# Compression of cached pages from set-out columns, sample scores on 64-column tiles, an earlier rounding in FFN2

## The chip, the cores and the metric

The kernel runs on one core of a Trainium2 chip. The metric is the device time of one launch in microseconds (us); the profile gives the span of the instructions, and the time of a run lies about 2 us above it.

## What is computed

One step of a decoder layer for 512 prompt tokens and 8 samples of 8 new tokens, all in float32. The tokens pass a first feed-forward layer (FFN1), a mixer of sparse attention and a state-space scan, and a second feed-forward layer (FFN2), each between norms. Two parts matter here. Cached keys and values are compressed in blocks of 64 rows, and the queries score compressed blocks, selected blocks and a window; and each FFN is a SwiGLU.

```python
def compress_blocks(kv_blocks, cmp_pe, w_cmp):
    out = jnp.einsum('bnlhcd,lcde->bnhce', kv_blocks, w_cmp, preferred_element_type=jnp.float32)
    return out + jnp.einsum('lcd,lcde->ce', cmp_pe, w_cmp, preferred_element_type=jnp.float32)

def swiglu(x, w_in, w_out):
    gate, up = jnp.split(x @ w_in, 2, axis=-1)
    return (jax.nn.silu(gate) * up) @ w_out

    s_c = jnp.einsum('btkgd,bnkd->bkgtn', q, kc) * scale + head_bias(c_dist)      # compressed blocks
    s_s = jnp.einsum('btkgd,btknld->btkgnl', q, k_sel) * scale + bias             # selected blocks
    s_w = jnp.einsum('btkgd,bskd->bkgts', q, wkv[..., 0, :]) * scale + bias       # window
```

Here b = 8 samples, t = 8, k = 4 key-value heads, g = 4 query heads on each, d = e = 64, l = 64 rows of a block, h = 4, c = 2 (key and value). A sample has 8 cached pages of 128 rows, 64 pages in all, named by a page table. The model width is 1,024, the FFN's inner width 2,816.

## The kernel before, in words

Work is cut into blocks of instructions, with a barrier between; each block holds a stream for PE, DVE, ACT, POOL and SP, tied by semaphores. SP and ACT also issue DMAs, each on a queue of its own, in the order of their streams.

**setup (L243)** compresses the 64 pages. SP and ACT first load tables, the tokens and the weights `wd` (L277 and after), then pages (`load_pages`), each 256 KB as 128 partitions of 512 floats (h, c, d); the pages lie side by side in `pg`. Ten pages go out on each queue before a wait on the turned tokens and norm gains (`s_xt`, `s_g`), 22 after it. Between, ACT sends the bias tables to scratch (L321 to L323, counted by `s_scr`). PE takes pages in three lots: 16 pages with 64 columns (a column is a block's half-page and head), 24 with 96, 24 with 97, the last column being `cmp_pe`. For each lot, c and d, four matmuls (L401) take 64 rows of weights and 64 rows of pages; the moving operand is one (c, d) of all columns of the lot, read from `pg` with a stride of P = 128 floats:

```python
rhs = bass.AP(rows.tensor, rows.offset + c0 * P + c * 64 + d + odd, [rows.ap[0], [P, n]])
m = pe.matmul(PS[col:col + 64, 2 + 2 * c + half, c0:c0 + n], wd[r, c * HD + d + odd, :], rhs, ...)
```

A lot is 256 such matmuls; the trace counts each matmul of plain float32 as two, so 512 pairs of a matmul and a weight load. `mm[c]` counts finished lots. DVE adds the crossed halves of each c after the third lot (L453 to L460). The first norm runs beside: ACT squares eight slices (`Norm.square`, L507), which wait for `s_scr`, as they overwrite the rows the scratch tables come from; DVE adds them (`Norm.add`, L514), PE sums over partitions (`Norm.total`, L519), ACT takes the root (L541, L543). ACT then rounds x to its high part (L347) and DVE takes the low part (L451). SP's last step, after the first lot, loads the first weights of FFN1.

**ffn (L605)** has 22 chunks of 128 inner columns, two sides (gate and up) each. A float32 weight is split into a rounded high part (ACT, `round_piece`, L752) and a low part (DVE, `rest_of_piece`, L813); PE makes three passes of 128x128 weights on 2 x 288 tokens (L492): high by high, low by high, high by low. In FFN2 (`tail` not None) chunk 0 goes slice by slice with the norm of the sub-layer before; PE sums the squares (L531), ACT takes the root of the norm (`take_root`, L541, L543), and only in the loop over chunks comes `round_piece(0, 1)`, then DVE's `rest_of_piece(0, 1)` after the first gating (L844).

**attend_prompt (L1779)** loads the compression weights again in 4 slices of 16 d for each half (`load_cmp`, L901) and compresses the prompt's blocks (L1891): 32 stationary columns against 128 contiguous moving ones.

**attend_sample (L2339)** goes through the eight samples. SP loads 8 pages and a window (1 MB) into one of three slots; sample b + 3 is loaded after the output of b (`S["ov"]`). POOL copies the keys out of the rows (L2428), PE turns them (L2459), ACT and DVE bring them back. `scores(b)` then multiplies the queries with them: 4 matmuls of 512 columns for pages, by half (two) and pair of heads p (two), 2 for the window, 2 for new keys:

```python
for half in range(2):
    for p in range(2):
        m = pe.matmul(PS[:, 1 + half, :], qbd[:, b, p, :], kt[:, p, 512 * half:512 * half + 512], start=(p == 0), stop=(p == 1))
```

`qbd` holds the queries of 16 heads x 8 tokens as 128 columns; those that don't belong to pair p are zero, so the two matmuls of p are added up. L2522 does the same for the compressed blocks of all samples at the start. `values(b)` turns the weights (L2490) and multiplies the values, on column tiles of 32 (L2498, L2508, L2515). PE's order is scores(b), values(b - 1), keys(b + 1).

Of the kernel before, what the change touches and what calls it, by code (L numbers as in the profile page):

```python
# [105 lines left out]
def known(i):  # L106

    return isinstance(i, int)
# [24 lines left out]
def build(nc, io, out):  # L133
    with ExitStack() as ctx:
# [108 lines left out]
        def setup(nrm, pages, x, ahead):  # L243


            FIRST, MIDDLE = 24, 40
            pg = at(0, ALL_PAGES * 512 + P)
            o = ALL_PAGES * 512 + P
            NCOL = N_KV * ALL_PAGES + 1
            lots = [(N_KV * FIRST, N_KV * (MIDDLE - FIRST)), (0, N_KV * FIRST), (N_KV * MIDDLE, NCOL - N_KV * MIDDLE)]  # L250
            wd = at(o, 2 * HD, HD)
            s_pe, s_w, s_cross = (sem("cp_" + n) for n in ("pe", "w", "cross"))
            ld_p = [sem(f"cp_pages{s}") for s in range(3)]
            lot_pages = [MIDDLE - FIRST, FIRST, ALL_PAGES - MIDDLE]
            mm = [sem(f"cp_mm{s}") for s in range(2)]
# [4 lines left out]
            def load_pages(eng, lot, first, count):  # L260
                with eng.Fori(0, count) as j:
                    page = eng.value_load(page_sb[0:1, bass.ds(j + first, 1)], min_val=0, max_val=N_POOL - 1)
                    eng.dma_start(pg[:, bass.ds((j + first) * 512, 512)],
                                  cache[bass.ds(page, 1), :, :].rearrange("a p n -> (a p) n")).then_inc(ld_p[lot], 16)
# [7 lines left out]
            assert FIRST * 512 >= 8760 + LEN_R + LEN_W + LEN_F + 8  # L272
# [6 lines left out]
            with nc.Block() as block:  # L279
                @block.sync  # L280
                def _(sp):
# [6 lines left out]
                    for i in range(4):  # L288
                        sp.dma_start(xnat[:, i, :], io["x_prompt"][0, i * P:(i + 1) * P, :]).then_inc(ld_x, 16)
                    sp.dma_start(xnat[0:NS, 4, :], io["x_sample"].rearrange("b t d -> (b t) d")).then_inc(ld_x, 16)  # L290
                    for j in range(8):
                        sp.dma_start(wd[0:64, 16 * j:16 * j + 16, :], kh[:, 16 * j:16 * j + 16, :]).then_inc(s_w, 16)

                    sp.wait_ge(s_page, 16)
                    load_pages(sp, 0, FIRST, 8)
                    load_pages(sp, 2, MIDDLE, 2)
                    sp.wait_ge(s_xt, 10)
                    sp.wait_ge(s_g, 2)
                    load_pages(sp, 1, 0, 12)
                    load_pages(sp, 2, MIDDLE + 2, 10)  # L300
# [4 lines left out]
                def _(act):  # L305
                    with nc.allow_non_contiguous_dma(reason="rows of 256 bytes; small vectors spread over partitions"):
# [5 lines left out]
                        for j in range(8):  # L312
                            act.dma_start(wd[64:P, 16 * j:16 * j + 16, :], kh[:, 16 * j:16 * j + 16, :]).then_inc(s_w, 16)
# [28 lines left out]
                    for k in range(KD):  # L342
                        nrm.square(act, k)
# [2567 lines left out]
```

## Time and profile before

| | |
|---|---|
| median of 3 runs | 1925.14 us (1922.84 to 1927.01) |
| the profiled execution | 1925.21 us, span 1923.1 us |
| mean granted clock of TensorE | 0.957 |
| PE busy | 1771.6 us (92%), 15,035 matmuls |
| DVE, ACT, POOL busy | 792.8 us (41%), 603.1 us (31%), 99.9 us (5%) |

A line of the timeline is the start in us, the busy time in us, the engine, the line of the kernel, the operation, the tiles (written <- read), the stationary tile (for PE) and the shape, and how many instructions it puts together; in brackets stands the idle time before it and what ended it. PEld is TensorE's weight load, SPq and ACTq are DMA issues. The granted clock is the share of TensorE's full speed. setup is the stretch from 0 to 131 us, the samples' attention that from 1196 to 1331, and the second chunk of FFN2 begins at 1486.87.

### The profile page before, as it was taken

What the parts mean: (1) busy time and instruction counts of PE and PEld (TensorE: products, weight loads), DVE (VectorE), ACT (ScalarE), POOL (GpSimd) and SP (SyncE); (2) the same over time, 40 slices, a digit from 0 to 9 for tenths busy, and PEclk for the clock granted to TensorE, in tenths of its full rate; (3) what the DMA queues carried; (4) which work ended last, traced back from release to release, by engine and by line L of the source; (5) the groups of instructions that cost most, each with busy time, mean ns of one, the idle gap of its engine ahead of it and who ended that gap; (6) DMA issues with size and microseconds to landing.
All of it is one profiled execution on the core that took longest, in us unless ns stands there. A gap on an engine that the chain in (4) does not pass through costs nothing. (4 is left out here: it accounts for less than half of the span.)

```text
span 1923.1 us, 36353 instructions
## 1 busy us (share of the span) xinstructions
PE 1771.6 (92%) x15035; PEld 1671.3 (87%) x15035; DVE 792.8 (41%) x1464; ACT 603.1 (31%) x963; POOL 99.9 (5%) x125
## 2 busy tenths in 40 slices
PE   4899999999979999999969998887996999999997
PEld 3789999999979999997748887656996999999996
DVE  3124343432234125745555665434425344443223
ACT  0123222221124212225346665334325222222122
POOL 0000000000000000101200001341000000000000
PEclk8899999999989999998879999898998999999998
DMA  9703444343221343222251003664311222223321
GB/s 291 245 26 121 147 152 155 111 115 91 75 64 45 94 107 85 77 54 64 84 144 46 23 1 88 190 206 129 98 57 33 80 84 80 84 81 93 91 75 49
DMA packets 257905, 189.15 MB, mean 98 GB/s; under 512 B 29892, under 2 KB 228032, under 8 KB 257635
## 3 DMA queue, kind: packets, MB, share of 16 engines
q1 hardware_dynamic: 249032, 173.43, 31.0%
q10 hardware_dynamic: 8764, 14.18, 2.4%
q8 instruction: 79, 1.29, 0.3%
q14 instruction: 30, 0.25, 0.0%
HBM read 176.14 MB, written 24.81 MB: 104 GB/s over the span
## 5 line engine op out<-in xcount | busy, mean ns | idle before, releaser
L492 PE MATMUL PS<-f_x_h,f_w_h 128*128 128x288 f32 x1408 | 305.8, 299 | 20.0 <-DVE f_w_l L813 12.1
L492 PE MATMUL PS<-f_x_l,f_w_h 128*128 128x288 f32 x1408 | 303.5, 297 | 0.0
L492 PE MATMUL PS<-f_x_h,f_w_l 128*128 128x288 f32 x1408 | 303.3, 297 | 0.0
L492 PEld LDWEIGHTS PS<-f_x_h,f_w_h 128*128 128x128 f32 x1408 | 229.4, 190 | 22.5 <-DVE f_w_l L813 13.3
L492 PEld LDWEIGHTS PS<-f_x_l,f_w_h 128*128 128x128 f32 x1408 | 228.8, 190 | 0.0
L492 PEld LDWEIGHTS PS<-f_x_h,f_w_l 128*128 128x128 f32 x1408 | 228.7, 190 | 0.0
L752 ACT CAST f_w_h<-f_raw 128x1024 fp32r<-128x1024 f32 x88 | 92.1, 1048 | 419.5 <-PE PS L492 342.4
L492 PE MATMUL PS<-f_h_h,f_out_w_h 128*128 128x288 f32 x704 | 150.8, 296 | 0.0
L492 PE MATMUL PS<-f_h_h,f_out_w_l 128*128 128x288 f32 x704 | 150.7, 296 | 0.0
L492 PE MATMUL PS<-f_h_l,f_out_w_h 128*128 128x288 f32 x704 | 150.6, 295 | 0.0
L809 DVE TENSOR_TENSOR f_out_w_l<-f_out_raw,f_out_w_h 128x1408 fp32r<-128x1408 f32 x32 | 52.0, 1625 | 187.8 <-ACT f_out_w_h L746 187.8
L813 DVE TENSOR_TENSOR f_w_l<-f_raw,f_w_h 128x1024 fp32r<-128x1024 f32 x88 | 107.7, 1225 | 44.5 <-ACT f_w_h L752 44.5
L492 PEld LDWEIGHTS PS<-f_h_h,f_out_w_h 128*128 128x128 f32 x704 | 113.4, 189 | 0.0
L492 PEld LDWEIGHTS PS<-f_h_l,f_out_w_h 128*128 128x128 f32 x704 | 113.2, 188 | 0.0
L492 PEld LDWEIGHTS PS<-f_h_h,f_out_w_l 128*128 128x128 f32 x704 | 112.8, 188 | 0.0
L746 ACT CAST f_out_w_h<-f_out_raw 128x1408 fp32r<-128x1408 f32 x32 | 43.9, 1371 | 178.9 <-PE PS L492 168.1
L492 PE MATMUL PS<-mk_x_h,mq_w_h 128*128 128x288 f32 x448 | 96.3, 296 | 0.7 <-ACT arena L1119 0.7
L401 PE MATMUL PS<-arena 64*64 64x64 f32 (+2 forms) x1536 | 75.7, 376 | 22.6 <-DMA arena<-in_cache_cmp_kv 15.2
L492 PE MATMUL PS<-mk_x_h,mq_w_l 128*128 128x288 f32 x448 | 96.0, 296 | 0.0
L492 PE MATMUL PS<-mk_x_l,mq_w_h 128*128 128x288 f32 x448 | 95.8, 296 | 0.0
L844 DVE TENSOR_TENSOR f_silu<-PS,norm_rows 128x576 f32<-128x576 f32 x44 | 33.3, 757 | 151.2 <-PE PS L492 143.0
L401 PEld LDWEIGHTS PS<-arena 64*64 64x64 f32 x1536 | 68.7, 169 | 29.2 <-issue 24.8
(404 smaller groups left out, 3087.5 us busy)
## 6 DMA issues: line engine op xcount, KB each, us to landing
f_raw<-in_ffn_w_in SPq DMA_DIRECT2D x88, 512.0 KB, 3.9
f_out_raw<-in_ffn_w_out SPq DMA_DIRECT2D x32, 704.0 KB, 4.5
arena<-in_cache_slc_kv SPq DMA_DIRECT2D x64, 256.0 KB, 3.1
mq_raw<-in_w_in SPq DMA_DIRECT2D x20, 512.0 KB, 3.8
arena<-in_cache_cmp_kv SPq DMA_DIRECT2D x32, 256.0 KB, 14.7
arena<-in_cache_cmp_kv ACTq DMA_DIRECT2D x32, 256.0 KB, 14.9
arena<-in_cache_win_kv SPq DMA_DIRECT2D x8, 1024.0 KB, 7.7
mo_raw<-in_w_out SPq DMA_DIRECT2D x16, 512.0 KB, 3.6
```

The lines of the kernel that those rows point to most:

```text
L401: m = pe.matmul(PS[col:col + 64, 2 + 2 * c + half, c0:c0 + n], wd[r, c * HD + d + odd, :], rhs, start=(d == 0), stop=(d == HD - 2))
L492: m = pe.matmul(PS[:, bank + half, 0:HALF], a[:, wk, :], b[:, xk, half * HALF:(half + 1) * HALF], start=start and j == 0, stop=stop and j ...
L746: act.copy(ow[s].h, pieces.raw[s]).then_inc(o_h[s], 1)
L752: act.copy(ws[side].h, raw[side]).then_inc(s_h[side], 1)
L809: dve.tensor_tensor(ow[s].l, pieces.raw[s], ow[s].h_f32, ALU.subtract).then_inc(o_l[s], 1)
L813: dve.tensor_tensor(ws[side].l, raw[side], ws[side].h_f32, ALU.subtract).then_inc(s_l[side], 1)
L844: dve.tensor_tensor(cut(silu[j]), both(4 * j), cut(rstd[:, :]), ALU.mult).then_inc(s_gate, 1)
```

## The change

setup takes four lots of 16 pages. Pages arrive in eight units of eight, in four places; DVE copies each unit, by c, into `set_out`, where the 64 or 65 columns of one (c, d) are contiguous (the copy reads with a stride of 128 floats). PE waits for these copies (`s_out_of`), the loads of units 4 to 7 for their place, the copies of lot 2 for the first lot's matmuls. DVE makes one add of the norm between copies, ACT's squares move ahead of the small vectors and between page loads, its rounding of x ahead of the root. Weights load in slices of 8 d of both c. FFN2 rounds the first side of chunk 1 ahead of the root. The sample scores go to one half of the columns for each pair. The prompt's compression weights load in 8 slices of 8 d.

```diff
-            lots = [(N_KV * FIRST, N_KV * (MIDDLE - FIRST)), (0, N_KV * FIRST), (N_KV * MIDDLE, NCOL - N_KV * MIDDLE)]
+            LOTS, EIGHT = 4, 8
+            BY_LOT = N_KV * 2 * EIGHT
+            place = [12288, 16384, 28800, 8192]
+            columns = [BY_LOT] * (LOTS - 1) + [BY_LOT + 1]
+            set_out = [at(o, 2, HD, n) for o, n in zip((20608, 0, 20608, 12288), columns)]
...
+            def load_pages(eng, u, first):
+
+                if u >= 4:
+                    eng.wait_ge(s_out_of, 2 * (u - 4) + 2)
+                with eng.Fori(0, 4) as j:
...
@@ ACT
-                    load_pages(act, 1, 12, 12)
-                    load_pages(act, 2, MIDDLE + 14, 10)
+                    load_pages(act, 3, 4)
+                    act.wait_ge(s_scr, 48)
+                    for k in range(KD):
+                        if 3 <= k < 7:
+                            load_pages(act, k + 1, 4)
+                        nrm.square(act, k)
...
+                    act.wait_ge(mm[1], 2)
+                    for k in range(KD):
+                        act.activation(x.h[:, k, :], xT[:, k, :], ACT.Copy, scale=gain(k)).then_inc(s_xh, 1)
...
-                    act.wait_ge(s_scr, 48)
-
-                    for k in range(KD):
-                        nrm.square(act, k)
                     nrm.take_root(act)
-                    act.wait_ge(mm[1], 2)
...
@@ PE
-                        pe.wait_ge(ld_p[lot], 16 * lot_pages[lot])
+                        c0, n = BY_LOT * lot, columns[lot]
                         for c in range(2):
+                            pe.wait_ge(s_out_of, 4 * lot + 3 + c)
...
+                                    m = pe.matmul(PS[col:col + 64, 2 + 2 * c + half, c0:c0 + n], wd[r, c * HD + d + odd, :],
+                                                  set_out[lot][r, c, d + odd, :], start=(d == 0), stop=(d == HD - 2))
...
@@ DVE
-                    for k in range(1, KD):
+
+                    def pages_set_out(u):
+                        lot, first = u // 2, 32 * (u % 2)
+                        dve.wait_ge(ld_p[u % 4], 16 * EIGHT * (u // 4 + 1))
+                        for c in range(2):
+                            if lot == 2:
+                                dve.wait_ge(mm[c], 1)
+                            dve.tensor_copy(set_out[lot][:, c, :, first:first + 32],
+                                            stage[:, place[u % 4]:place[u % 4] + 512 * EIGHT].rearrange("p (m c d) -> p c d m", m=32, c=2)[:, c, :, :]
+                                            ).then_inc(s_out_of, 1)
+
+                    for u in range(6):
+                        pages_set_out(u)
+                        if u < 5:
+                            nrm.add(dve, u + 1)
+                    for k in range(6, KD):
                         nrm.add(dve, k)
+                    dve.wait_ge(s_pe, 32)
+                    dve.wait_ge(s_out_of, 12)
+                    dve.tensor_copy(set_out[3][:, :, :, BY_LOT], pe_row.rearrange("p (c d) -> p c d", c=2)).then_inc(s_pe_set, 1)
+                    for u in range(6, 8):
+                        pages_set_out(u)
+                    dve.wait_ge(s_out_of, 16)
...
@@ FFN2, ACT
                     if tail is not None:
+                        nrm.prime(act, 2)
+                        round_piece(0, 1)
                         nrm.take_root(act, 6, KD)
...
@@ FFN2, DVE
+                    if tail is not None:
+                        rest_of_piece(0, 1)
                     dve.wait_ge(nrm.root, 2)
...
@@ attend_sample, PE
+                    def pair(p):
+
+                        return slice(64 * p, 64 * p + 64)
...
-                                m = pe.matmul(PS[:, 1 + half, :], qbd[:, b, p, :], kt[:, p, 512 * half:512 * half + 512], start=(p == 0), stop=(p == 1))
+                                m = pe.matmul(PS[pair(p), 1 + half, :], qbd[:, b, p, pair(p)], kt[:, p, 512 * half:512 * half + 512], start=True, stop=True)
```

The window, the new keys and the compressed blocks (L2477, L2479, L2522) change in the same way.

## Rows read from the trace of the kernel before

**Rows 1.** setup, L401 alone, in five stretches: PE and PEld busy (instructions), granted clock, DMA share, GB/s

```profile
core 0: us, PE busy (x) PEld busy (x), PEclk, DMA share, GB/s
...
51.00:57.40 6.40, 4.85 (x128) 4.54 (x128) 1.00 1.05 385
57.40:63.70 6.30, 4.83 (x128) 4.53 (x128) 0.73 1.05 386
100.80:121.00 20.20, 20.14 (x370) 17.68 (x374) 1.00 0.01 2
```

**Rows 2.** The timeline of setup

```profile
30.83 0.44 ACTq L323 DMA_DIRECT2D scr_n<-norm_rows  x1
...
44.89 5.13 PE L401 MATMUL PS<-arena 64*64 64x64 f32 x135 [15.18 <-DMA arena<-in_cache_cmp_kv]
51.04 4.85 PE L401 MATMUL PS<-arena 64*64 64x64 f32 x128 [1.02 <-issue]
...
130.06 0.87 DVE L460 TENSOR_TENSOR norm_rows<-norm_rows,PS 64x257 f32<-64x257 f32 x2
```

**Rows 3.** DMA queues and issues of setup, 0 to 145 us (KB each, us from issue to landing)

```profile
q8 instruction: 13, 0.21, 0.6%
...
scr_n<-norm_rows ACTq DMA_DIRECT2D x1, 104.0 KB, 15.3
```

**Rows 4.** The timeline of the samples' attention

```profile
1205.01 3.74 PE L2522 MATMUL PS<-kc_all,arena 128*128 128x16 f32 x32
...
1233.99 1.22 PE L2515 MATMUL PS<-arena 128*32 128x64 f32 x72
...
1238.23 3.67 PE L2469 MATMUL PS<-arena 128*128 128x512 f32 x8
...
1247.19 1.22 PE L2515 MATMUL PS<-arena 128*32 128x64 f32 x72
...
1252.15 1.17 POOL L2428 COPY arena<-arena 128x512 f32<-128x512 f32 x2 [2.46 <-DMA arena<-in_cache_win_kv]
...
1264.30 1.22 PE L2515 MATMUL PS<-arena 128*32 128x64 f32 x72
```

**Rows 5.** The timeline of FFN2's second chunk

```profile
1480.72 1.13 PE L531 MATMUL PS<-norm_rows,sq 128*128 128x288 f32 x4
...
1484.53 1.03 ACT L752 CAST f_w_h<-f_raw 128x1024 fp32r<-128x1024 f32 x1
...
1486.87 0.85 PE L492 MATMUL PS<-f_x_h,f_w_h 128*128 128x288 f32 x2 [5.02 <-DVE f_w_l L813]
...
1489.05 1.22 DVE L813 TENSOR_TENSOR f_w_l<-f_raw,f_w_h 128x1024 fp32r<-128x1024 f32 x1
...
1490.87 0.68 PE L492 MATMUL PS<-f_x_h,f_w_l 128*128 128x288 f32 x2
...
1492.06 0.43 PE L492 MATMUL PS<-f_x_h,f_w_l 128*128 128x288 f32 x2
```

**Rows 6.** DVE's groups of setup, 0 to 145 us, by shape (busy us, mean ns)

```profile
L451 DVE SCALAR_TENSOR_TENSOR f_x_l<-xT,gT,f_x_h 128x576 fp32r<-128x576 f32 x8 | 5.9, 823 | 12.4 <-ACT f_x_h L347 12.4
...
L415 DVE CAST su_hot_r<-arena 33x1664 fp32r<-33x1664 f32 x1 | 1.0, 1010 | 0.0
...
L220 DVE TENSOR_SCALAR norm_rows<-norm_rows,pe_c 128x256 f32<-128x256 f32 x2 | 0.8, 450 | 0.0
...
L217 DVE COPY pe_c<-norm_rows 128x1 f32<-128x1 f32 x2 | 0.2, 146 | 0.0
```

**Rows 7.** The timeline in the prompt's attention: a reduction that hops 32 floats

```profile
1000.16 0.37 DVE L2208 TENSOR_REDUCE arena<-sq 128x32 f32<-128x128 f32 x1
```

**Rows 8.** The timeline: matmuls on tiles of 32 columns, and one line on the whole array

```profile
964.28 1.05 PE L1475 MATMUL PS<-arena 128*32 128x512 f32 x4
...
1003.52 2.33 PE L1891 MATMUL PS<-arena 64*32 64x128 f32 x128 [0.20 <-ACT arena L2051]
...
1010.58 3.35 PE L1891 MATMUL PS<-arena 64*32 64x128 f32 x112 [1.65 <-issue]
...
1235.14 0.66 PE L2459 MATMUL PS<-sq,norm_rows 128*128 128x128 f32 x4
```

More of the change, by code:

```diff
@@ L258, in setup, with load_weights @@
             cache = io["cache_cmp_kv"].rearrange("a n p h c d -> (a n) p (h c d)")
[L260 to L264, printed above, removed]
+            def load_weights(eng, half):
+                for j in range(8):
+                    eng.dma_start(wd[64 * half:64 * half + 64, :, :].rearrange("p (c d) e -> p c d e", c=2)[:, :, 8 * j:8 * j + 8, :],
+                                  kh.rearrange("l (c d) e -> l c d e", c=2)[:, :, 8 * j:8 * j + 8, :]).then_inc(s_w, 16)
+            def load_pages(eng, u, first):
+                if u >= 4:
+                    eng.wait_ge(s_out_of, 2 * (u - 4) + 2)
+                with eng.Fori(0, 4) as j:
+                    page = eng.value_load(page_sb[0:1, bass.ds(j + (EIGHT * u + first), 1)], min_val=0, max_val=N_POOL - 1)
+                    eng.dma_start(stage[:, bass.ds(j * 512 + (place[u % 4] + 512 * first), 512)],
+                                  cache[bass.ds(page, 1), :, :].rearrange("a p n -> (a p) n")).then_inc(ld_p[u % 4], 16)
             xnat = at(0, 5, D_MODEL)
@@ L773, in _ @@
                             final = known(c) and c == KF - 1
-                            if not final:
+                            early_piece = known(c) and c == 0 and tail is not None
+                            if not final and not early_piece:
                                 round_piece(0, c + 1)
-                            else:
+                            if final:
                                 round_out(0, 0)
@@ L844, in _ @@
                             dve.tensor_tensor(cut(silu[j]), both(4 * j), cut(rstd[:, :]), ALU.mult).then_inc(s_gate, 1)
-                            if not final:
+                            early_piece = known(c) and c == 0 and tail is not None
+                            if not final and not early_piece:
                                 rest_of_piece(0, c + 1)
-                            else:
+                            if final:
                                 rest_of_out(0, 0)
@@ L1844, in _ @@
                 def _(sp):
-                    for q in range(2):
+                    for q in range(4):
                         load_cmp(sp, 0, q)
@@ L2521, in _ @@
                         for p in range(2):
-                            m = pe.matmul(PS[:, 6, 16 * b:16 * b + 16], qbd[:, b, p, :], kc_all[:, p, :, 8 * b:8 * b + 8], start=(p == 0), stop=(p == 1))
+                            m = pe.matmul(PS[pair(p), 6, 16 * b:16 * b + 16], qbd[:, b, p, pair(p)], kc_all[:, p, :, 8 * b:8 * b + 8], start=True, stop=True)
                     m.then_inc(S["cs"], 1)
```

71 lines of the change are left out of this document (32 added, 39 removed).

## The prediction

> **What bounds the kernel now.** The page comes first: PE is busy for 92% of the span, so a gain has to come from PE's work or from the little time in which PE stands still. The diff touches four places, and I read the profile at each, since its share of the whole says nothing on a stage of 130 us.
>
> *Setup.* The table of windows, for the compression line L401 alone, gives 128 pairs (a matmul and its weight load) in each stretch of 6.3 to 6.4 us while DMA moves 385 GB/s, at granted clock 1.00 as at 0.73 [rows 1]. So TensorE's clock isn't what limits them. Once the pages have landed, 96 or 97 columns go at 20.14/370 = 54 ns a pair at clock 1.00 [rows 1]; 64 columns took 4.85/128 = 38 ns. That is 0.56 to 0.59 ns a column, and what these forms share is a moving operand read with a stride of 128 floats. The timeline shows PE waiting 15.18 us for pages and starting at 44.89, then, after 135 pairs, a gap of 1.02 put down to "issue" and a stretch of just 128 [rows 2]. 128 pairs are 256 instructions; the instruction queue moved 13 packets, 0.21 MB, 16 KB each, while two data queues kept the engines full [rows 3]. I read the gap as instructions arriving late under load. Setup ends for PE when DVE has crossed the halves, 130.06 + 0.87 = 130.9 [rows 2].
>
> *Samples.* Each turn of the eight-sample pipeline ends with L2515, which starts at 1233.99, 1247.19, 1264.30: turns of 13.2 and 17.1 us in alternation. In the long one POOL waits for the window cache from DMA [rows 4]. In the short one PE is never idle for long: 8 score matmuls of 512 columns take 3.67 us [rows 4], 0.43 each, and the window's four make it 5.2.
>
> *FFN2.* PE stands 5.02 us before 1486.87, released by the DVE subtraction of the second chunk's weights; these were rounded at 1484.53, only after the root of the norm. PE comes back at half clock: three passes start 0.48 us apart around 1490.87 and 0.27 around 1492.06, which are 288-column pairs at 1.2 and 2.4 GHz [rows 5].
>
> **The change, part by part.** *Setup, start.* Pages of the first lot are the same 16, complete at 44.9. New: they must be copied first. The DVE copies alternate with the norm's adds, the first add needs two ACT squares, and those now wait for the scratch tables: issued at 30.83 [rows 2], landed 15.3 us later [rows 3], so 46.1; four more pages of 256 KB ahead of them in the queues, at 385 GB/s, are 2.7 us and make 48.8. Two squares of 0.6 (L752 takes 1.03 for 1,024 columns, these have 576, [rows 5]) and an add of 0.8 (L451's 823 ns for the same shape, [rows 6]) give 50.8. Behind ACT's new wait stand its half of units 4 to 7 with the later squares among them: unit 4 goes out at 50 instead of 45, when its place is copied, and the queues still hold unit 3 by then.
>
> One copy moves 2,048 elements with reads 128 floats apart. No row has that. From below: a contiguous cast of 1,664 takes 1.01 us, so 1.2. From above: a reduction hopping 32 floats, 0.37 us for 128 elements [rows 7], less the 0.15 of a one-element copy, is 1.7 ns each, so 3.7. Nearest is L220, reading every fourth float: (450 - 146)/256 = 1.19 ns, so 2.6 us [rows 6], which I take. PE starts at 50.8 + 2.6 = 53.4, 8.5 us later than now.
>
> *Setup, matmuls.* Four lots of 512 pairs are 16 blocks of 128; 1,536 pairs become 2,048. Contiguous columns: from below, L2515 with 64 columns, 72 in 1.22 us [rows 4], 14 ns each without the 0.2 of a tail, so 1.8; from above, 6.4 as under load today. Nearest is L1891, half rows and contiguous: 128 in 2.33 and 112 in 3.35 [rows 8], mean 3.0; I take 3.1. Lot 0 runs under load: 53.4 + 3.1 (already fetched) + 3 x 6.4 = 75.7, when the pages (eight to a unit, 2.1 MB, 5.5 us; the second unit at 44.9) are nearly in, at 78. Then 12 x 3.1 = 37.2, the norm's total 1.1 (as L531, [rows 5]) and the crossing of c=1, 4 x 0.43 = 1.8: 115.8. Against 130.9: **-15.1**. DVE's data is no bound: the copies of lot 2 wait until lot 0 has left their buffer, and behind them on DVE stand three adds and the rest; seven copies after 75.7, 18.2, and 2.6 of adds give 96.5 (at 3.7 a copy, 104), while the last half-lot begins at 107. Ends of this term: +24.5 (6.4 us throughout) to -24.5 (1.8; then copies to 96.5, eight low parts of x, 6.6, and all crossings, 3.4, end at 106.5).
>
> Runs of 2 KB in place of 4 KB, here and in the prompt's weights: no row separates them. A gain is at most the 4.7 us that lie between L1891's two stretches, 1005.85 to 1010.58 [rows 8]; a loss I exclude, since page rows of 2 KB give 385 GB/s now [rows 1]. I take 0.
>
> *Samples.* Each pair's 64 heads get their own half of the columns. Two matmuls on disjoint column tiles may run together: L1475, 512 columns on quarters, does four in 1.05 us where four of 0.43 would be 1.72, so two at a time [rows 8]. Then the 12 become six: -2.6 us a sample. The compressed scores, 32 in 3.74 us, fall to about 1.5. The short turn goes from 13.2 to 10.6. The long one keeps the load's latency: the load of the third sample ahead goes out only on the output of this one, so two turns keep 17 us of load and shed one 2.6, three times: 7.8. The head sheds 2.2 + 2.6, the first output 2.6; closer loads may give back 1.2: **-14**. Ends: -7.8 (loads set everything) to -23 (8 x 2.6 + 2.2).
>
> Does a change of tile cost anything? L2459 on the whole array starts at 1235.14 [rows 8], before the last 32-column matmul ended at 1233.99 + 1.22 = 1235.21 [rows 4], so I take nothing. The Trainium skill, "TensorEngine Tiling (Array Packing)", Key Properties, says otherwise: changing the tiling mode drains TensorE. The row does not show it; what it would cost is rival G.
>
> *FFN2.* The rounding moves ahead of the root: chunk 0's first side is done some 0.8 before L531 starts at 1480.72, so the weights are rounded by 1481.0 (1.03) and subtracted by 1482.3 (1.22), after L531 ended at 1481.85 [rows 5]. PE starts side 0 4.6 us sooner, and nine groups at half clock return to full, 9 x 0.21 = 1.9. But then side 1 is late: its weights come at 1490.3 today, about 0.9 sooner with one rounding fewer ahead in ACT's queue, so 1489.4, while side 0 ends at 1482.3 + 24 x 0.266 = 1488.7. Side 1 starts at 1489.4, not at 1486.87 + 9 x 0.48 + 15 x 0.266 = 1495.2: **-5.8**. Ends -3 (half clock stays, side 1 no sooner) to -6.9. The root isn't delayed: ACT is free until 1481.9.
>
> *Sum.* The profiled execution took 1925.21, as the median (1925.14): 1925.2 - 15.1 - 14 - 5.8 = **1890.3**.
>
> **Rivals.** *B, slower.* Instructions keep arriving at 6.4 us for 128 pairs after the transfers end. For it: the gap named "issue" falls where 256 instructions end [rows 2], L1891's last stretch begins with one of 1.65 [rows 8], and there are a third more pairs. Against: 370 pairs in 20.2 us without one [rows 1], once DMA was quiet, though at 6.9 us a block that proves little. Setup +24.5: 1925.2 + 24.5 - 19.8 = 1929.9. It decides from about 6.0 us a block, where setup eats the 19.8 of the other parts.
>
> *C, supply no limit.* Blocks at 1.8 once the pages are in: setup -24.5, 1880.9. For it: L2515's pace. Against: L1891's 3.35. The Trainium skill, "Runtime: NRT & Kernel Launch", on instruction fetch, has the crossing of a 16 KB boundary mostly hidden, which is this case; the gaps of 1.0 us under load [rows 2] don't agree with it, those after the transfers would have to.
>
> *D, tiles don't overlap.* Two 64-column tiles run one after the other, and the score change does nothing: 1904.3. For it: no row has 64-column tiles of 512. Against: L1475.
>
> *E, loads set the samples.* Only -7.8: 1896.5. For it: every second turn ends in the DMA wait [rows 4].
>
> *G, tile changes cost.* Each time that PE passes between whole array and half columns it waits until the array is empty. Priced by what four matmuls of 128 columns last beyond their streaming (0.66 us [rows 8], less 0.43 for 512 columns [rows 4]), 0.23 us, and with two or three changes a sample, that is 0.6 a sample, 5 in all: samples -9, 1895.3. The row's overlap speaks against it.
>
> *F, copies dearer than any row,* over 6 us each: 16 of them take setup to where it is now or later, 1905 and up.
>
> **How the numbers follow.** Forecast 57%; C 15; E 8; D 8; G 4; B 5; F 3. C's and the forecast's combinations reach down to 1876, D's up to 1905; beyond lie part of F and B, and C with the samples' best end: 1876 to 1905. About 0.2%, 3.9 us, is what a measurement of this kernel can tell from no change: slower by more is B alone with the worst of F, 5%; within, 3%; faster 92%.
>
> **What would show it.** In the changed profile: L401 starting near 53.5; copies of 2.6 us; blocks of 128 pairs at 3.1 after 78, and the last crossing near 116; gaps "issue" of B's size would prove it. Score matmuls at 0.21 a piece and turns of 10.6 and 17 between L2515's starts; equal spans for two would be D. The wait before FFN2's second chunk under 1 us, a new one of 0.7 before its second side. Wrong above all, and the sum with it: copies above 4 us, or a DMA wait in setup because places free late.

## The result, and the profile after

The changed kernel takes 1906.82 us (median of 6 runs, 1901.67 to 1912.56) against 1924.99 for the kernel before (6 runs): a ratio of 0.990, with a 95% interval of 0.9881 to 0.9919. It is 18.2 us faster, where 34.9 were forecast, and lies above the range. The sign was right, the size was half. The profiled execution took 1905.84, its span 1904.0.

Where did the 19.1 us between the two spans come from? I followed the four places again, lining up the two traces matmul by matmul. First setup, in the timeline of the changed kernel (DVE's copies are now L463, the compression matmuls L410, the crossing L490, FFN1's matmuls L522).

```profile
51.71 3.91 PE L410 MATMUL PS<-arena 64*64 64x64 f32 x136 [21.74 <-DVE arena L463]
...
58.03 3.69 PE L410 MATMUL PS<-arena 64*64 64x64 f32 x128 [2.41 <-issue]
...
64.24 3.35 PE L410 MATMUL PS<-arena 64*64 64x64 f32 x128 [2.51 <-issue]
...
90.94 5.55 PE L410 MATMUL PS<-arena 64*64 64x64 f32 x256 [7.12 <-issue]
...
97.85 2.09 PE L410 MATMUL PS<-arena 64*64 64x64 f32 x128 [1.36 <-issue]
...
101.31 2.09 PE L410 MATMUL PS<-arena 64*64 64x64 f32 x128 [1.36 <-issue]
...
105.31 2.10 PE L410 MATMUL PS<-arena 64*64 64x64 f32 x128 [1.91 <-issue]
...
126.79 0.87 DVE L490 TENSOR_TENSOR norm_rows<-norm_rows,PS 64x257 f32<-64x257 f32 x2
...
130.32 0.85 PE L522 MATMUL PS<-f_x_h,f_w_h 128*128 128x288 f32 x2 [4.49 <-DVE f_w_l L846]
```

The work did what contiguous columns promised: a block of 128 pairs (a matmul and its weight load) takes 2.09 us of PE at a granted clock of 1.00 (16 ns a pair) instead of 4.85 [rows 2]. But after each 128 pairs stands a gap named issue, and the blocks begin 3.5 to 4.0 us apart where DMA is quiet (97.85, 101.31, 105.31), 6.2 us where pages load (58.03, 64.24), and once, ahead of 90.94, PE waits 7.12 us. Between 97 and 126 us PE begins eight blocks, and the instruction queue moves eight packets of 16 KB; in the kernel before, whose blocks last 7.0 us, it moves four in the same stretch. Setup's last crossing ends at 126.79 + 0.87 = 127.7, against 130.9 before. FFN1 starts 3.3 us sooner, at 130.32 instead of 133.59; 15.1 were forecast. The waits of PE for instructions over setup say the same, in the kernel before and then in the changed one (us in total, times, longest), and below them stands the start of FFN1 before:

```profile
PE PS L401 <- issue: 7.4, 5, 1.9
```

```profile
PE PS L410 <- issue: 30.5, 13, 7.1
```

```profile
133.59 0.85 PE L492 MATMUL PS<-f_x_h,f_w_h 128*128 128x288 f32 x2 [4.51 <-DVE f_w_l L813]
```

The copies aren't to blame: 16 of them at 1948 ns, by DVE's groups of setup.

```profile
L463 DVE COPY arena<-arena 128x2048 f32<-128x2048 f32 x16 | 30.4, 1948 | 19.8 <-DMA arena<-in_cache_cmp_kv 10.7 <-PE PS L410 9.1
```

Second, the samples, in the timeline from 1196 on (L2509 are the page scores, L2517 the window's, L2555 the last value matmuls, the new L2515).

```profile
1197.49 1.12 PE L2495 MATMUL PS<-sq,norm_rows 128*128 128x128 f32 x4 [2.67 <-POOL norm_rows L2464]
...
1204.60 1.11 PE L2562 MATMUL PS<-kc_all,arena 128*64 128x16 f32 x32
...
1225.86 1.22 PE L2555 MATMUL PS<-arena 128*32 128x64 f32 x72
...
1230.17 1.94 PE L2509 MATMUL PS<-arena 128*64 128x512 f32 x8
...
1236.59 1.22 PE L2555 MATMUL PS<-arena 128*32 128x64 f32 x72
...
1252.52 0.87 PE L2555 MATMUL PS<-arena 128*32 128x64 f32 x46
...
1319.67 0.54 PE L2555 MATMUL PS<-arena 128*32 128x64 f32 x22 [1.79 <-issue]
```

The eight page scores take 1.94 us instead of 3.67 [rows 4]: two tiles of 64 columns do overlap, to nearly half the time. The 32 compressed ones take 1.11 instead of 3.74, less than the 1.5 that I took. The first short turn is 10.7 (1225.86 to 1236.59), as forecast, and the long one after it 15.9; the two later short ones are 12.1 and 12.7, the later long ones 18.3 and 16.5. L2555 now has gaps of its own, named issue, 5.2 us in four, two of them in these short turns:

```profile
PE PS L2555 <- issue: 5.2, 4, 1.8
```

The stage of before begins and ends with these two lines:

```profile
1197.22 0.66 PE L2459 MATMUL PS<-sq,norm_rows 128*128 128x128 f32 x4 [2.67 <-POOL norm_rows L2428]
...
1329.54 1.22 PE L2515 MATMUL PS<-arena 128*32 128x64 f32 x72
```

It was 133.5 us long and is 122.7 (1197.49 to 1319.67 + 0.54): 10.8 less, where 14 were forecast.

Third, FFN2's second chunk:

```profile
1471.11 0.53 PE L522 MATMUL PS<-f_x_h,f_w_h 128*128 128x288 f32 x2 [0.69 <-DVE f_w_l L846]
1477.97 0.53 PE L522 MATMUL PS<-f_x_h,f_w_h 128*128 128x288 f32 x2 [0.21 <-DVE f_w_l L846]
```

The wait of 5.02 is 0.69, a second one of 0.21 stands before side 1, and the chunk runs at a granted clock of 1.00, where before it was 0.52 from 1486 to 1492: 6.86 us from one side to the other, where it took 8.65. Lined up matmul by matmul, the two traces part by another 6.0 us here, as forecast (5.8).

Fourth, the prompt's attention, whose compression weights now load in eight slices for each half instead of four. The kernel before comes first, then the changed one (ACT's squares are L2046 before and L2082 now, the matmuls that add them up L1878 and L1914, the compression L1891 [rows 8] and L1927).

```profile
984.22 3.19 ACTq L903 DMA_DIRECT2D arena<-in_w_cmp  x4
...
991.53 6.73 PE L1878 MATMUL PS<-arena,sq 128*128 128x288 f32 x16 [5.14 <-ACT arena L2046]
```

```profile
983.82 5.40 ACTq L939 DMA_DIRECT2D arena<-in_w_cmp  x8
...
993.33 6.88 PE L1914 MATMUL PS<-arena,sq 128*128 128x288 f32 x16 [7.34 <-ACT arena L2082]
...
1009.09 2.09 PE L1927 MATMUL PS<-arena 64*32 64x128 f32 x113 [1.13 <-issue]
```

Two things happen, and both are the change's. Eight requests keep ACT busy issuing for 5.40 us instead of 3.19, ACT's squares behind them come later, and PE waits 7.34 us for them instead of 5.14: 2.2 lost. Then the compression no longer waits for its weights: it takes 5.7 us (1005.47 to 1011.17) instead of 10.4 (1003.52 to 1013.93): 4.7 gained. The stretch from this part's first matmul to the last of the compression is 27.3 us instead of 29.7, so 2.4 less, where nothing was forecast.

The four make 3.3 + 10.8 + 6.0 + 2.4 = 22.5, the spans differ by 19.1. The 3.4 between are lost at places that the change doesn't touch, where TensorE's granted clock dips at other moments; singly these are 1 to 2 us, and they go both ways. The windows of PE from 150 to 160 us show one such dip: the kernel before, then the changed one, then the kernel before with the sample scores alone (experiment 7), whose setup is that of before. The columns are PE's busy time and instructions, the granted clock, the DMA share and GB/s.

```profile
150.00:160.00 10.00, 8.99 (x67) 1.00 0.43 120
```

```profile
150.00:160.00 10.00, 10.00 (x69) 0.88 0.43 129
```

```profile
150.00:160.00 10.00, 7.79 (x47) 0.83 0.40 115
```

The profiled execution of before had no dip there, the other two had. At the samples the lead of 3.3 us is gone (1197.49 against 1197.22). That such a loss needs no change is shown by experiment 7: its kernel is that of before up to the samples, and its trace reaches them at 1205.16, 7.9 us later than the other trace of the same instructions. Which dips the change may have moved by ending setup otherwise isn't shown.

### The profile page after: what moved, and what is told of

Its sections match the earlier page's. It is cut to its first block and busy times, and to the rows that moved or that the text cites. A ratio compares the mean times of both kernels' runs of the same rounds, so it can differ in the third digit from the quotient of the medians.

```text
span 1904.0 us, 37416 instructions
## 1 busy us (share of the span) xinstructions
PE 1715.4 (90%) x15547; PEld 1626.1 (85%) x15547; DVE 821.5 (43%) x1481; ACT 604.4 (32%) x964; POOL 100.2 (5%) x125
## 3 DMA queue, kind: packets, MB, share of 16 engines
q8 instruction: 83, 1.36, 0.3%
## 5 line engine op out<-in xcount | busy, mean ns | idle before, releaser
L522 PE MATMUL PS<-f_x_h,f_w_h 128*128 128x288 f32 x1408 | 306.1, 299 | 15.4 <-DVE f_w_l L846 8.0
L522 PE MATMUL PS<-f_x_l,f_w_h 128*128 128x288 f32 x1408 | 303.6, 298 | 0.0
L522 PE MATMUL PS<-f_x_h,f_w_l 128*128 128x288 f32 x1408 | 303.3, 297 | 0.0
L522 PEld LDWEIGHTS PS<-f_x_h,f_w_h 128*128 128x128 f32 x1408 | 229.3, 190 | 18.0 <-DVE f_w_l L846 9.1
L522 PEld LDWEIGHTS PS<-f_x_l,f_w_h 128*128 128x128 f32 x1408 | 229.0, 190 | 0.0
L522 PEld LDWEIGHTS PS<-f_x_h,f_w_l 128*128 128x128 f32 x1408 | 228.7, 190 | 0.0
L522 PE MATMUL PS<-f_h_h,f_out_w_h 128*128 128x288 f32 x704 | 150.9, 296 | 0.0
L522 PE MATMUL PS<-f_h_l,f_out_w_h 128*128 128x288 f32 x704 | 150.7, 295 | 0.0
L522 PE MATMUL PS<-f_h_h,f_out_w_l 128*128 128x288 f32 x704 | 150.7, 296 | 0.0
L522 PEld LDWEIGHTS PS<-f_h_h,f_out_w_h 128*128 128x128 f32 x704 | 113.4, 189 | 0.0
L522 PEld LDWEIGHTS PS<-f_h_l,f_out_w_h 128*128 128x128 f32 x704 | 113.2, 188 | 0.0
L522 PEld LDWEIGHTS PS<-f_h_h,f_out_w_l 128*128 128x128 f32 x704 | 112.8, 188 | 0.0
L522 PE MATMUL PS<-mk_x_h,mq_w_h 128*128 128x288 f32 x448 | 96.3, 296 | 0.7 <-ACT arena L1155 0.7
L522 PE MATMUL PS<-mk_x_h,mq_w_l 128*128 128x288 f32 x448 | 95.9, 296 | 0.0
L522 PE MATMUL PS<-mk_x_l,mq_w_h 128*128 128x288 f32 x448 | 95.9, 296 | 0.0
L410 PE MATMUL PS<-arena 64*64 64x64 f32 (+1 forms) x2048 | 42.5, 252 | 52.2 <-issue 30.5
L891 DVE TENSOR_TENSOR f_prod<-f_silu,PS 128x576 f32<-128x576 f32 x44 | 33.2, 754 | 129.9 <-issue 72.2
## 6 DMA issues: line engine op xcount, KB each, us to landing
arena<-in_cache_cmp_kv ACTq DMA_DIRECT2D x32, 256.0 KB, 11.8
```

The lines of the kernel that those rows point to most:

```text
L522: m = pe.matmul(PS[:, bank + half, 0:HALF], a[:, wk, :], b[:, xk, half * HALF:(half + 1) * HALF], start=start and j == 0, stop=stop and j ...
L891: dve.tensor_tensor(cut(tmp[j]), cut(silu[j]), both(4 * j + 2), ALU.mult).then_inc(s_prod, 1)
```

## The experiments

Theory I: PE is fed its instructions in blocks of 256 (128 pairs of matmul and weight load), one after another; a block takes 3.5 to 4.0 us to come when DMA is quiet and 6.2 under load, so a block whose work is shorter than that gains nothing more. Theory II: the pairs' own work, or DVE's copies, set the pace. The changes are to the changed kernel unless said otherwise.

**1. Three lots.** Lots of 16, 16 and 32 pages, so 12 blocks in place of 16, with the same columns and copies.

```diff
-            LOTS, EIGHT = 4, 8
+            LOTS, EIGHT = 3, 8
...
-                            pe.wait_ge(s_out_of, 4 * lot + 3 + c)
+                            pe.wait_ge(s_out_of, (3, 7, 15)[lot] + c)
...
+                                    if lot == 2:
+                                        rhs = bass.AP(rhs.tensor, rhs.offset, [rhs.ap[0], [20480 - 12288, 2], [1, BY_LOT]])
```

> The changed kernel with setup in three lots of 16, 16 and 32 pages (64, 64 and 128 contiguous columns, the extra column for cmp_pe moved to the front of the first lot): 12 blocks of 128 pairs in place of 16, the same columns and the same copies. Theory I (PE is held by the supply of instructions, one block of 256 after another, every 3.5 to 4.0 us once the transfers have ended, whatever a pair costs): four blocks fewer, so the last crossing ends near 114 instead of 127.7 and the time falls by 12 to 14 us, to about 1893. Theory II (the pairs' own work or DVE's copies set the pace): no fewer columns and no fewer copies, so the last crossing stays within 2 us of 127.7 and the time at 1906.

1892.47 us against 1926.01 for before beside it: ratio 0.982 (0.9791 to 0.9849). The last crossing ends at 113.4. In the timeline, 259 pairs of 128 columns now take 7.44 us, 28.7 ns each, so a block's work is 3.7 us, about what its supply takes, and there is hardly a gap left:

```profile
96.64 7.44 PE L413 MATMUL PS<-arena 64*64 64x128 f32 x259
...
104.36 7.21 PE L413 MATMUL PS<-arena 64*64 64x128 f32 x253 [0.28 <-issue]
...
112.53 0.87 DVE L493 TENSOR_TENSOR norm_rows<-norm_rows,PS 64x257 f32<-64x257 f32 x2
```

The same columns with four blocks fewer end 14.3 us sooner: four times 3.6. The long gap, 3.60 us in this run, isn't what made the difference: the second lot ends at 95.4 against 96.4, so 13 of the 14 us come after it, where four blocks stand in place of eight. Theory I holds, II falls.

**2. Strided columns.** Four lots and all waits as in the change, but pages set out in their old order, so that PE reads with a stride of 128 floats and DVE doesn't.

```diff
-            set_out = [at(o, 2, HD, n) for o, n in zip((20608, 0, 20608, 12288), columns)]
+            set_out = [at(o, n, 2, HD).rearrange("p n c d -> p c d n") for o, n in zip((20608, 0, 20608, 12288), columns)]
...
```

> The changed kernel, but the pages are set out in their old order (each column's c and d together), so DVE copies with contiguous reads and PE again reads its 64 columns with a stride of 128 floats; lots, waits and instruction count are those of the change. Theory I: a block costs 4.85 us again, as before the change, which is more than the 3.5 to 4.0 of the supply, so the gaps named issue vanish after the transfers, blocks follow each other every 4.9 us, and with ten blocks left after the transfers setup ends 10 to 13 us later, near 139. Theory II (DVE's copies set the pace): contiguous copies take 1.2 us or less instead of 1.95, and setup ends sooner than 127.7.

The last crossing ends at 140.2, 12.5 us later, as theory I had it; the one run took 1925.3. The timeline shows 760 pairs without a gap, 36.6 ns each:

```profile
90.39 27.79 PE L410 MATMUL PS<-arena 64*64 64x64 f32 x760 [2.71 <-issue]
...
139.30 0.87 DVE L490 TENSOR_TENSOR norm_rows<-norm_rows,PS 64x257 f32<-64x257 f32 x2
```

and DVE's group has the copies at 1230 ns, where the changed kernel has 1948. So reading across costs PE 2.6 us of work a block (4.7 against 2.1) and DVE 0.7 us a copy; and where a block's work is 4.7 us, the gaps named issue are gone.

```profile
L463 DVE COPY arena<-arena 128x2048 f32<-128x2048 f32 x16 | 19.0, 1230 | 24.7 <-DMA arena<-in_cache_cmp_kv 14.7 <-PE PS L410 10.0
```

**3. Half the columns.** After the first step of each accumulation the matmuls take 32 of the 64 columns. Half of the cached blocks are compressed from their first rows alone, so this kernel leaves out part of the work.

```diff
+                                    w = n if d == 0 else n // 2
...
-                                                  set_out[lot][r, c, d + odd, :], start=(d == 0), stop=(d == HD - 2))
+                                                  set_out[lot][r, c, d + odd, 0:w], start=(d == 0), stop=(d == HD - 2))
```

> The changed kernel, but after the first step of each accumulation the compression matmuls take only the first half of their lot's columns (32 of 64), so half of the cached blocks are compressed from their first rows alone. Theory I (supply of instructions): after the transfers the blocks of 128 pairs still start 3.5 to 4.0 us apart and the last crossing ends within 1.5 us of 127.7, whatever a block costs. Theory II (the pairs' own work): if 64 columns are what a block's 2.1 us are spent on, it falls to about 1.1 us and setup ends 8 to 12 us sooner.

The last crossing ends at 128.7, 1.1 us later than with all columns (the one run took 1917.88). The windows of L411 have two stretches (busy time of the matmuls, of the weight loads, granted clock, DMA share, GB/s). From 91.6 to 113 the granted clock was 0.50, and 752 pairs took 21.07 us without a gap, 28 ns each, so 3.6 us a block: here PE's work at a granted clock of 0.50 happens to be as long as the supply, and the stretch tells nothing apart. From 120.7 on the clock was mostly full, and 253 pairs, nearly all of 32 columns, were 4.73 us of work in 6.30 us, with a block's start at 120.78 and the next at 124.24: 3.46 apart, as with 64 columns. Theory I holds there; and since 128 pairs took 2.06 us with half the columns too, the 16 ns of a pair with 64 columns aren't spent on its columns.

```profile
91.60:113.00 21.40, 21.07 (x752) 20.48 (x756) 0.50 0.02 5
120.70:127.00 6.30, 4.73 (x253) 4.48 (x253) 0.88 0.02 5
```

**4. The sample scores as before.** Undoes the four lines of the scores in the changed kernel.

```diff
-                                m = pe.matmul(PS[pair(p), 1 + half, :], qbd[:, b, p, pair(p)], kt[:, p, 512 * half:512 * half + 512], start=True, stop=True)
+                                m = pe.matmul(PS[:, 1 + half, :], qbd[:, b, p, :], kt[:, p, 512 * half:512 * half + 512], start=(p == 0), stop=(p == 1))
...
```

> The changed kernel with the sample scores as before: accumulated over both pairs of heads on all 128 columns. Theory I (the parts add up, and the two halves of the columns do run together): the stretch of the samples' attention is 10 to 12 us longer, the eight page-score matmuls of a sample take 3.67 us again instead of 1.94, the time is about 1917. Rival (the sample stage is set by its loads, and its gain in the trace is a shift of the granted clock): under 5 us longer, about 1910.

1920.38 (1910.71 to 1931.52, 10 runs) against 1926.01 for before: ratio 0.9967 (0.9939 to 0.9995), where the whole change had 0.990. The eight page scores take 3.67 us again. By the times the scores are worth 0.990 against 0.9967 of 1,925, some 13 us; in this trace the stage lasts 129.1 us (1204.51 to 1333.59), only 6.4 more than with them. The two don't agree closely, and the stage's length differs by some microseconds from one execution to the next, so between 6 and 13 us is what this run gives. Two gaps on instructions, 2.1 us, are left between the value matmuls, both after the last scores; with the scores of the change there were four.

**5. The FFN2 part alone**, put into the kernel before.

```diff
                     if tail is not None:
+                        nrm.prime(act, 2)
+                        round_piece(0, 1)
                         nrm.take_root(act, 6, KD)
...
+                    if tail is not None:
+                        rest_of_piece(0, 1)
                     dve.wait_ge(nrm.root, 2)
```

> The kernel before with the FFN2 part of the change alone (the first side of chunk 1 rounded ahead of the root). Theory I: PE's wait of 5.0 us ahead of the second chunk falls under 1 us, a second one of 0.2 to 0.7 us comes before its second side, the chunk runs at full clock, and FFN2 is 5 to 7 us shorter in the trace; the time falls by 6 us if the rest is undisturbed. Rival: the clock's dip only moves to another place in FFN2, 4 us or less.

Ratio 0.996 (0.9926 to 0.9995), 1920.38 against 1924.77. Lined up with the trace of before, this one gains 6.1 us at the place, and the waits ahead of the two sides are those of the whole change, 0.69 and 0.20:

```profile
1489.24 0.53 PE L492 MATMUL PS<-f_x_h,f_w_h 128*128 128x288 f32 x2 [0.69 <-DVE f_w_l L816]
1496.09 0.53 PE L492 MATMUL PS<-f_x_h,f_w_h 128*128 128x288 f32 x2 [0.20 <-DVE f_w_l L816]
```

**6. The long rows.** The compression weights and the tokens of the prompt load in runs of 4 KB again.

```diff
-                    eng.dma_start(wd[64 * half:64 * half + 64, :, :].rearrange("p (c d) e -> p c d e", c=2)[:, :, 8 * j:8 * j + 8, :],
-                                  kh.rearrange("l (c d) e -> l c d e", c=2)[:, :, 8 * j:8 * j + 8, :]).then_inc(s_w, 16)
+                    eng.dma_start(wd[64 * half:64 * half + 64, 16 * j:16 * j + 16, :], kh[:, 16 * j:16 * j + 16, :]).then_inc(s_w, 16)
...
```

> The changed kernel with the compression weights and the prompt's tokens loaded in the longer runs of before (4 KB a row and request; in the prompt's attention 4 slices of 16 d instead of 8 of 8). Theory I (the run length doesn't matter at 385 GB/s): setup ends within 1 us of 127.7, the prompt's compression within 1 us of its place. Rival (shorter runs help): pages land later and setup ends 2 to 5 us later, or the prompt's compression waits longer for its weights, up to 3 us.

The last crossing ends at 126.1, 1.5 us sooner, with 1902.64 in the one run. The long gap of instructions is 3.92 us in this trace instead of 7.12, and it differs between 2.7 and 7.1 in the other traces with the same transfers, so the 1.5 us aren't shown to come from the run length. In the prompt's compression the wait for weights is back, 2.30 us and after it an issue gap of 2.19; in exchange PE waits 5.13 us for ACT's squares instead of 7.34, as ACT issues four requests again and not eight. Both are seen in every trace: 5.1 to 5.2 us of that wait in the four with four slices, 7.3 to 8.0 in the ten with eight. From this part's first matmul to the last of the compression it is 29.2 us here, 27.3 in the changed kernel and 29.7 before, so the short runs are worth some 2 us at this place.

```profile
1005.87 0.54 PE L1924 MATMUL PS<-arena 64*32 64x128 f32 x15 [2.30 <-DMA arena<-in_w_cmp]
1008.60 3.04 PE L1924 MATMUL PS<-arena 64*32 64x128 f32 x113 [2.19 <-issue]
```

**7. The sample scores alone**, put into the kernel before (the same lines as in 4, the other way).

> The kernel before with the sample scores on two 64-column tiles alone. Theory I: the stretch of the samples' attention, from its first matmul to its last, is 9 to 12 us shorter, the page scores of a sample take 1.94 us instead of 3.67, and new gaps named issue, 4 to 7 us in all, stand inside the value matmuls (where the time of the scores had hidden the arrival of instructions). Rival (loads alone set the pace): no issue gaps, all of what is not gained is in waits for POOL, and the gain is 8 us or less.

Ratio 0.997 (0.9944 to 0.9996), 1916.84 against 1924.77. In the trace the stage is 121.0 us long (1205.16 to 1326.15), 12.5 less than before. The waits of PE from 1180 to 1340 hold the new gaps, 3.9 us in four, where before had none; the waits for POOL are 22.6 us against 17.4. So two things take from the samples' gain: the loads, which come as waits for POOL, and the instructions of the value matmuls.

```profile
PE PS L2459 <- POOL norm_rows L2428: 13.8, 6, 3.0
PE PS L2459 <- POOL arena L2428: 8.8, 4, 3.3
...
PE PS L2518 <- issue: 3.9, 4, 1.8
```

**8. An earlier start.** Three lots, and the second unit copied ahead of the norm's first add.

```diff
-                    for u in range(6):
-                        pages_set_out(u)
-                        if u < 5:
-                            nrm.add(dve, u + 1)
+                    pages_set_out(0)
+                    for u in range(1, 6):
+                        pages_set_out(u)
+                        nrm.add(dve, u)
```

> The version with three lots, and DVE copies the second unit ahead of the norm's first add instead of behind it, so that PE's first lot doesn't wait for ACT's squares. Theory I (PE's start was held by that add, and behind it by the scratch tables; then instructions set the pace at 6.2 us a block under load): PE starts at about 47 instead of 52.3, the first two lots end 3 to 5 us sooner, the last crossing ends at 109 to 111 instead of 113.4, and the time falls by 2 to 4 us against the three lots. Rival (the first lots end when the instructions under load have come, whenever PE starts): the second lot ends within 1 us of 95.4 and nothing is gained.

> The version with three lots once more, on the same chip as the one above and timed beside it, so that both stand against the same runs of the kernel before: 0.982 of it as in its first run; PE's first compression matmul starts near 52, setup's last crossing ends within 1.5 us of 113.4.

PE starts at 49.55 instead of 51.53, but the second lot ends at 94.3 against 96.3 of the repeated run and 95.4 of the first, and the last crossing at 112.8 (114.5 and 113.4): at most 1.7 us, and 1893.07 against 1890.05. The rival was nearer. What swallowed the start, as far as this run tells, is one gap, here 5.20 us ahead of 87.81, which lay at the same place in every run so far with the change's setup (3.6 us and 5.7 in the two runs with three lots):

```profile
87.81 3.69 PE L413 MATMUL PS<-arena 64*64 64x64 f32 x128 [5.20 <-issue]
```

**9. The long gap.** What did DMA do while PE waited? The view of DMA from 78 to 89 us of the changed kernel has 1,344 packets of 0.02 MB in all on ACT's queue, and two blocks of instructions in 11 us: the two transfers of the SSD skip gains, 2 KB each, written float by float, land only after 10 us.

```profile
q10 hardware_dynamic: 1344, 0.02, 6.2%
q8 instruction: 2, 0.03, 1.2%
...
small<-in_d_skip ACTq DMA_DIRECT2D x2, 2.0 KB, 10.0
```

So these gains were loaded as one row of 16 floats to each partition, and ACT spreads them.

```diff
-                        for half in range(2):
-                            act.dma_start(small[half * 64:half * 64 + 64, 3, 0:8],
-                                          bass.AP(io["d_skip"].tensor, half, [[0, 64], [2, 8]])).then_inc(s_small, 16)
+                        act.dma_start(small[:, 4, :], bass.AP(io["d_skip"].tensor, 0, [[0, P], [1, SSD_HEADS]])).then_inc(s_small, 16)
...
```

> The changed kernel, but the SSD skip gains come as one row of 16 floats to each partition (64 bytes, as the other small vectors) and ACT spreads them on the chip, in place of two transfers of single floats (1,024 packets of 4 bytes), which in the trace of the change fill ACT's queue from 78 to 88.5 while PE waits 7.1 us ahead of the block at 90.94. Theory I (those packets hold up the instructions of that block): the gap of 7.1 us falls to 1.4 to 2.9, all that follows in setup comes 4 to 5.5 us sooner, the last crossing ends at 122 to 124 instead of 127.7. Rival (the gap comes from FFN1's first weights, which load at the same time, or from the copies): it stays at 4 us or more.

The last crossing ends at 121.8, 5.8 us sooner, and the time is 1897.54, a ratio of 0.9834 (0.9796 to 0.9872). The long gap is gone: the blocks at its place wait 2.54 us (81.40, shown first) and 0.24. The longest gap of setup is now 4.11, ahead of 64.72, while pages load. Of the 5.8 us, 0.9 is a lead that PE has before the gains are asked for (76.02 against 76.91); the other 4.9 come in the next four blocks. In the 11 us from 78 on, three blocks of instructions land and not two:

```profile
81.40 6.67 PE L411 MATMUL PS<-arena 64*64 64x64 f32 x256 [2.54 <-issue]
```

```profile
q10 hardware_dynamic: 432, 0.02, 2.8%
q8 instruction: 3, 0.05, 1.8%
```

**10. The parts together.** Three lots with the one row, then with the earlier start too.

> The version with three lots and the skip gains loaded as one row. Theory I: the gap of 3.6 to 5.7 us near 89 falls to about 2, the second lot ends near 92 instead of 95.4, and the last crossing ends at 109 to 111 instead of 113.4. Rival: no change beyond 1 us.

> Three lots, the second unit copied ahead of the norm's first add, and the skip gains as one row. Theory I (the stall on instructions near 85 had swallowed the earlier start): now the start's 2 to 5 us come through to the end, the last crossing ends at 106 to 109, and the time is 4 to 7 us under the three lots alone, about 0.979 of the kernel before. Rival: the copies of the last units, which wait for their pages, now end last, and the last crossing stays at 110 or later.

The last crossing ends at 107.8 and at 106.3; the times are 1885.39 (ratio 0.9802, 0.9767 to 0.9836) and 1884.75 (0.9784, 0.9757 to 0.9810). This repeats experiment 9: from the second lot's first block to the next lot or the norm's total behind it pass 15.0 to 16.0 us in the three traces with the one row, 19.7 to 21.5 in six with the single floats (the change, three lots twice, experiments 4, 6 and 8). With the gap gone the start, 3.0 us earlier, is worth 1.6 us in the trace, which the times can't tell. The second version is the fastest: 2.2% under before, where the change has 1.0%. Its last crossing:

```profile
105.38 0.87 DVE L494 TENSOR_TENSOR norm_rows<-norm_rows,PS 64x257 f32<-64x257 f32 x2
```

## Why the prediction was wrong, step by step

*Setup: the start.* 51.71 measured, 53.4 forecast. The tables landed at 47.7 instead of 48.8 and a copy took 1.95 us instead of 2.6, nearer the contiguous end of the bounds than the row of every fourth float that I took.

*Setup: the blocks.* This is the step that failed: the price of a block, 3.1 us. I took it from the mean of L1891's two stretches [rows 8], that is, from the busy time of matmuls. The busy time is 2.09; the period, which the supply of instructions sets, is 3.5 to 4.0. The mean was no price either: its two stretches are the same matmuls at granted clocks of 1.00 and 0.51 (18 and 29 ns a pair), and in the changed kernel, at 1.00, they take 17 and 18. The twelve blocks after the first lot took from 76.9 to 125.8, or 4.1 each with the norm's total and the long gap in it. Setup so ended at 127.7 and not at 115.8. Of these 11.9 us, 1.2 had gathered by the end of the first lot, whose first block I took as already fetched (3.1) and which was followed by the next after 6.3; by experiment 9 some 4.9 are the long gap, for which the sum had no term at all; and the rest, 5.7, is twelve blocks at 3.6 instead of 3.1.

Rival B had the mechanism, instructions that come too slowly also after the transfers, but at 6.4 us, the price under load; the truth lay between B and the forecast, and the range didn't take it in, since I gave B 5% and let the sum stand at the forecast's end. The evidence was in the rows: the second of those stretches begins with a gap of 1.65 named issue [rows 8]. I named it for B in one clause and then priced the block without it. What I called too little proof for the other side, 370 pairs without a gap at 6.9 us a block [rows 1], was indeed none: 6.9 us is longer than any period of the supply measured here, but for those with the long gap.

The Trainium skill, "Runtime: NRT & Kernel Launch", Instruction fetch mechanics, has blocks of 256 instructions fetched ahead while the engine works, at a cost that is mostly hidden. The size agrees, 128 pairs a block; the hiding doesn't: 1.36 us of each 3.46 stand open (97.85 to 101.31), since a block's work, 2.09 us, is done before the next block is there. In these runs the fetch was hidden only where a block's work was longer, as with 128 columns, 3.7 us. The measurement decides.

*DVE's data.* Right: no wait for the copies after 51.71, and the copies ended at 89.8 (forecast 96.5), well before the last lot.

*The run length.* I took 0 and excluded a loss, looking at the rate of the transfers alone. In setup no effect is shown. In the prompt's attention there was a loss of 2.2 us, on a path that the prediction didn't follow: ACT has to issue twice as many requests ahead of its squares. The gain there was 4.7: the pause between L1891's two stretches shrank from 4.7 to 1.1, and the stretch after it ran at a granted clock of 1.00 instead of 0.51. Together that left 2.4 (experiment 6: some 2).

*Samples.* The tiles overlap as priced and the first short turn is 10.7 (10.6), but the gain is 10.8 and not 14: the sum didn't have the gaps on instructions between the value matmuls, 5.2 us in four, which make the later short turns 12.1 and 12.7. The kernel before has none of them. Rival E, the loads alone, gave 7.8.

Rival G, a cost of 0.23 us at each change of tile, isn't borne out. From the start of the last eight transposes on the whole array to the start of the scores it is 1.05 us before, where no tile changes (1237.18 to 1238.23), and 1.12 now, where one does (1229.05 to 1230.17): 0.07 us. The Trainium skill, "TensorEngine Tiling (Array Packing)", Key Properties, has a change of tiling mode drain TensorE; by these starts a drain, if there is one, costs no more than that.

*FFN2.* Right in size and in mechanism, down to the second wait, 0.21 where 0.7 was forecast.

*The sum.* -3.3 instead of -15.1, -10.8 instead of -14, -6.0 instead of -5.8, -2.4 instead of 0 in the prompt's attention, and +3.4 lost elsewhere. So setup was short of its forecast by 11.8 us and the samples by 3.2, and that the last two nearly cancel is luck.

## What to carry to other kernels

Short matmuls have a floor that their own cost doesn't show: here, one block after another, 128 of them with their weight loads never came faster than every 3.4 us, or 5 to 6 while DMA was full. Before making such a loop's work cheaper, divide its length by the number of blocks of 256 instructions; if that is near the floor, make fewer and wider instructions instead (four blocks fewer were worth 14 us, where halving the columns was worth nothing). Smaller transfers have a price on the engine that issues them: four more requests kept ACT 2.2 us longer from the work that PE waited for. And a gap named issue in the middle of a transfer-heavy stretch may be some other transfer's doing: look for a queue with a thousand tiny packets.

## What the chip showed that I had not expected

Two transfers of 2 KB each, in single floats, took 10 us to land, and without them PE was through the next four blocks 4.9 us sooner (experiment 9). The kernel before issues the same two, but there its longest gap of issue in setup is 1.9 us; its blocks of 96 columns had 7.0 us of work each.

TensorE ran at two paces under the same granted clock of 1.00. In FFN2's steady stretch the kernel before, and nearly every other execution, starts 752 matmuls in 100 us (133 ns each), the execution of experiment 7 starts 772 (130 ns), and so does that of three lots with the one row (771 from 1550 to 1650); the windows of PE of the kernel before and of experiment 7:

```profile
1500.00:1600.00 100.00, 100.00 (x752) 1.00 0.29 83
```

```profile
1500.00:1600.00 100.00, 100.00 (x772) 1.00 0.29 85
```

Over the whole of FFN2 that is some 7 us, as much as a part of this change. The runs of one kernel scatter by up to 24 us (1909.28 to 1933.77 for the kernel before, beside experiments 3 and 5 to 7); the pace and the dips of the clock are two things that differ between executions, and that they are all of it isn't shown. What sets the pace stays open. The size of a part was therefore read from the trace at its place, and only the sum from the times.
